# Input weights converted by their own loads, the norm's gain moved into the scaling of x, and a second bank for rotations

## The edit

The gain is no longer multiplied into the weights. It comes as a tile of 128 x 1024 float32, the row repeated on all partitions, and one `scalar_tensor_tensor` multiplies x by 1/rms and by it; before, that was a `tensor_scalar`. The weights come in 13 loads of 128 x 8 x 256 elements on GpSimd's queue, float32 in DRAM and bf16 in SBUF, straight into `w16`; each has a semaphore, TensorE waits for it, and the four staging tiles and both engines' scalings are gone. The first of these loads is issued at once, the other 12 after x's tile 1 has come. The bank of `va_ps` becomes a second `rot_ps`, and mixer A's V takes its turn in the ring of `pj_ps`. x's tiles 4 to 7 are now loaded after weight blocks 2 to 5 instead of after the projection groups 3 to 6, and the constants' semaphore is split, so that TensorE's first transposes wait for the identity alone.

```diff
-        w16=sb("w16", [128, 8, E_IN], BF16), gain_sb=sb("gain_sb", [128, 8], F32), gv=sb("gv", [128, 4], F32),
+        w16=sb("w16", [128, 8, E_IN], BF16), gainb=sb("gainb", [128, D], F32), gv=sb("gv", [128, 4], F32),
         ident_sb=sb("ident_sb", [128, 128], BF16),
-        wst=[sb(f"wst{i}", [128, 4, 256], F32) for i in range(NWS)],
         xs16=[sb(f"xs16_{i}", [128, D], BF16) for i in range(4)],
...
 
     def wait_pj_free(e, g):
 
-        x = PJ_GROUPS.index(GROUPS[g])
-        if x < NPJ:
+        if g < NPJ:
             return
-        n, kind, i = PJ_GROUPS[x - NPJ]
+        n, kind, i = GROUPS[g - NPJ]
         if kind == "qk":
             e.wait_ge(s_ta, chain(n, i) + 1)
         elif kind == "vb":
             e.wait_ge(s_vb, n * 4 + i + 1)
+        elif kind == "va":
+            e.wait_ge(s_va, n + 1)
         else:
             e.wait_ge(s_g16, n * 8 + i + 1)
 
     def pj(g):
-        return pj_ps[PJ_GROUPS.index(GROUPS[g]) % NPJ]
+        return pj_ps[g % NPJ]
 
     def wait_xsT(e, n):
         if n == 0:
...
             wait_pj_free(e, g)
             wait_xsT(e, n)
             if n == 0:
-                wait_scaled(e, 2 * wblock(col) + 1)
+                e.wait_ge(d_w[wblock(col)], 16)
             for dc in range(8):
                 i = e.matmul(pj(g)[:], lhsT=w16[:, dc, col:col + 128], rhs=xsT[n % 2][:, dc, :],
                              start=(dc == 0), stop=(dc == 7))
...
                 e.wait_ge(s_lnv, k - 1)
             e.matmul(ms_ps[k % 2][:], lhsT=bones_sb[:], rhs=sq16[k % NCH][:], start=True, stop=True).then_inc(s_ms, 1)
             e.wait_ge(s_qc, k + 1)
-            if k >= 1:
-                e.wait_ge(s_tb, k)
-            e.matmul(rot_ps[:], lhsT=rmat_sb[:], rhs=qc16[k % NCH][:], start=True, stop=True).then_inc(s_rot, 1)
+            if k >= 2:
+                e.wait_ge(s_tb, k - 1)
+            e.matmul(rot_ps[k % 2][:], lhsT=rmat_sb[:], rhs=qc16[k % NCH][:], start=True, stop=True).then_inc(s_rot, 1)
 
         def project_vb(n, g, j):
             wait_pj_free(e, g)
             if n == 0:
-                wait_scaled(e, 2 * wblock(C_VB + 256) + 1)
+                e.wait_ge(d_w[wblock(C_VB)], 16)
+                e.wait_ge(d_w[wblock(C_VB + 256)], 16)
             for dc in range(8):
                 i = e.matmul(pj(g)[:], lhsT=xsT[n % 2][:, dc, j * 128:(j + 1) * 128], rhs=w16[:, dc, C_VB:C_VB + 512],
                              start=(dc == 0), stop=(dc == 7))
             i.then_inc(s_pj, 1)
 
-        def project_va(n):
-            if n >= 1:
-                e.wait_ge(s_va, n)
+        def project_va(n, g):
+            wait_pj_free(e, g)
             for j in range(4):
                 for dc in range(8):
-                    i = e.matmul(va_ps[:, j, :], lhsT=xsT[n % 2][:, dc, j * 128:(j + 1) * 128],
+                    i = e.matmul(pj(g)[:, 128 * j:128 * j + 128], lhsT=xsT[n % 2][:, dc, j * 128:(j + 1) * 128],
                                  rhs=w16[:, dc, C_VA:C_VA + 128], start=(dc == 0), stop=(dc == 7))
             i.then_inc(s_pj, 1)
 
-        e.wait_ge(d_const, 5 * 16)
+        e.wait_ge(d_ident, 16)
         for j in range(4):
             e.wait_ge(s_xs16, j + 1)
             for c in range(8):
...
             elif kind == "vb":
                 project_vb(n, g, i)
             elif kind == "va":
-                project_va(n)
+                project_va(n, g)
             else:
                 project_fm(n, g, GATE[i])
 
...
             e.wait_ge(s_tr, j + 1)
             e.activation(out=xsT[0][:, :, j * 128:(j + 1) * 128], in_=tr_ps[j][:], func=AF.Copy).then_inc(s_x0, 1)
 
-        def scale_weights(h):
-
-            c0 = WCOLS[h // 2]
-            e.wait_ge(d_ws[h % NWS], 16 * (h // NWS + 1))
-            for x in range(4):
-                dc = 4 * (h % 2) + x
-                i = e.activation(out=w16[:, dc, c0:c0 + 256], in_=wst[h % NWS][:, x, :], func=AF.Identity,
-                                 scale=gain_sb[:, dc:dc + 1])
-            i.then_inc(s_wa, 1)
-
-        e.dma_start(out=ident_sb[:], in_=T["ident"]).then_inc(d_const, 16)
-        e.dma_start(out=gain_sb[:], in_=T["gain_pc"]).then_inc(d_const, 16)
+        e.dma_start(out=ident_sb[:], in_=T["ident"]).then_inc(d_ident, 16)
+        e.dma_start(out=gainb[:], in_=T["gain_b"]).then_inc(d_gain, 16)
         for k in (2, 3):
             load_x_tile(e, k)
         for j in range(4):
...
                     squares(4 * (n + 2) + i - 4)
 
     def vector(e):
-        def scale_weights(h):
-
-            c0 = WCOLS[h // 2]
-            if h == 0:
-                e.wait_ge(d_const, 5 * 16)
-            e.wait_ge(d_ws[h % NWS], 16 * (h // NWS + 1))
-            for x in range(4):
-                dc = 4 * (h % 2) + x
-                i = e.tensor_scalar(out=w16[:, dc, c0:c0 + 256], in0=wst[h % NWS][:, x, :],
-                                    scalar1=gain_sb[:, dc:dc + 1], scalar2=None, op0=ALU.mult)
-            i.then_inc(s_w, 1)
-
         def scale_x(k):
             e.wait_ge(s_rs, k + 1)
             if k >= 4:
...
                     e.wait_ge(s_tr, k - 3)
                 else:
                     e.wait_ge(d_xsT[(k // 4 - 1) % 2], 64 * (k // 8))
-            e.tensor_scalar(out=xs16[k % 4][:], in0=xt[k % NXT][:], scalar1=rstd[:, k:k + 1], scalar2=None,
-                            op0=ALU.mult).then_inc(s_xs16, 1)
+            if k == 0:
+                e.wait_ge(d_gain, 16)
+            e.scalar_tensor_tensor(out=xs16[k % 4][:], in0=xt[k % NXT][:], scalar=rstd[:, k:k + 1], in1=gainb[:],
+                                   op0=ALU.mult, op1=ALU.mult).then_inc(s_xs16, 1)
 
         def rotate_cos(n, g, i):
             k = chain(n, i)
...
             e.wait_ge(s_rot, k + 1)
             if k >= NCH:
                 e.wait_ge(s_tc, k - NCH + 1)
-            e.tensor_tensor(out=tb[k % NCH][:], in0=rot_ps[:], in1=sinb[n % 2][:], op=ALU.mult).then_inc(s_tb, 1)
+            e.tensor_tensor(out=tb[k % NCH][:], in0=rot_ps[k % 2][:], in1=sinb[n % 2][:], op=ALU.mult).then_inc(s_tb, 1)
 
         def normalise(n, i):
             k = chain(n, i)
...
             e.wait_ge(s_pj, g + 1)
             if n >= 1:
                 e.wait_ge(d_vast, 16 * n)
-            e.tensor_copy(out=vast[:], in_=va_ps[:]).then_inc(s_va, 1)
+            e.tensor_copy(out=vast[:], in_=pj(g)[:].rearrange("p (j e) -> p j e", j=4)).then_inc(s_va, 1)
 
         def keep_turned(j):
             e.wait_ge(s_tr, j + 1)
...
         scale_x(2)
         keep_turned(1)
         scale_x(3)
-        for h in range(4):
-            scale_weights(h)
-
-        weights_at = {0: (4, 5), 1: (6, 7), 3: (8, 9), 5: (10, 11), 6: (12, 13), 8: (14, 15), 9: (16, 17)}
         for g, (n, kind, i) in enumerate(GROUPS):
             after_chunk = g and GROUPS[g - 1][1] == "qk"
             if kind == "vb":
...
                 rotate_cos(n, g, i)
                 if i >= 3:
                     normalise(n, i - 3)
-                if n == 0:
-                    for h in weights_at.get(i, ()):
-                        scale_weights(h)
                 if 0 < n < NTB - 1 and i in (1, 3, 5, 7):
                     scale_x(4 * (n + 1) + i // 2)
             elif kind == "va":
...
     def gpsimd(e):
         w_view = T["w_in"].rearrange("(c p) e -> p c e", p=128)
 
-        def load_weights(h):
-            c0 = WCOLS[h // 2]
-            if h >= NWS:
-                wait_scaled(e, h - NWS)
-            e.dma_start(out=wst[h % NWS][:], in_=w_view[:, 4 * (h % 2):4 * (h % 2) + 4, c0:c0 + 256]).then_inc(d_ws[h % NWS], 16)
-
         def add(k):
             cs = k % NCH
             e.wait_ge(s_ta, k + 1)
...
             e.tensor_copy(out=kp16[x % NKP][:].rearrange("p (j a r) -> p r a j", a=NA, r=NR),
                           in_=o16[k % NSO][:].rearrange("p (r a j) -> p r a j", a=NA, r=NR)).then_inc(s_kp, 1)
 
-        for h in range(10):
-            if h == 2:
+        for b, c in enumerate(WCOLS):
+            if b == 1:
 
                 e.wait_ge(d_xt[1], 64)
-            load_weights(h)
-
-        weights_at = {0: (10, 11), 2: (12, 13), 4: (14, 15), 5: (16, 17), 7: (18, 19), 8: (20, 21), 9: (22,), 10: (23,),
-                      11: (24,), 12: (25,)}
+            e.dma_start(out=w16[:, :, c:c + 256], in_=w_view[:, :, c:c + 256]).then_inc(d_w[b], 16)
         for k in range(NTB * NQK):
             add(k)
-            for h in weights_at.get(k, ()):
-                load_weights(h)
 
             i = k % NQK
             for x in range(k - 4, k + 1) if i == NQK - 1 else (k - 4,):
...
                     store_qk(n, i - 5)
                 if n == 0 and 3 <= i < 7:
 
-                    e.wait_ge(s_pj, i + 1)
+                    e.wait_ge(d_w[2 + i - 3], 16)
                     load_x(4 + i - 3)
                 if 0 < n < NTB - 1 and i in (3, 5, 7, 9):
                     turn_x(4 * (n + 1) + (i - 3) // 2)
...
-    gain_pc = np.ascontiguousarray(f32(norm_gain).reshape(8, 128).T)
```

(25 more changed lines are left out.)

## The program it belongs to

```python
hdn = rmsnorm(x, norm_gain)                  # x * rsqrt(mean(x*x) + EPS) * gain, gain per feature of D=1024
proj = einsum("bsd,de->bse", hdn, w_in)      # 1024 x 3328
q_a, k_a, v_a, g_a, q_b, k_b, v_b, g_b = split(proj)   # widths 512 128 128 512 512 512 512 512
q, k = rope(rmsnorm(q, q_norm), pos), rope(rmsnorm(k, k_norm), pos)    # per head of 64, both mixers
o_a = banded_attention(q_a, k_a, v_a, 127, sinks) * silu(g_a)
o_b = dilated_attention(q_b, k_b, v_b) * silu(g_b)     # (128,1), (512,4), (2048,16)
out = x + concat(o_a, o_b) @ w_out
```

## Where the time went without the edit

| | before |
|---|---|
| median of 3 executions | 1018.47 us (1018.3 to 1019.42) |
| profiled execution, and its span | 1020.31 us, 1018.7 us |
| PE, DVE, ACT, POOL busy over the span | 814.7, 665.2, 644.4, 364.9 us |
| mean granted clock of TensorE, all cores | 0.925 to 0.943 |
| first projection matmul | 27.4 us |
| first square of block 1's chunk 0 | 128.7 us |
| mixer A's V of block 0 and of block 7 (first and last `vast`) | 107.1 and 519.5 us |
| last gate matmul of block 7 | 532.5 us |
| 0 to 110 us: software queue (only `wst<-w_in`) | 13.63 MB, 43.4% of 16 engines |
| 0 to 110 us: queue 1 (x, tables, stores) | 7.42 MB, 32.7% of 16 engines |
| 180 to 240 us: PE, DVE, ACT busy; granted clock | 53.78, 41.62, 42.32 us; 1.00 |
| 90 to 120 us: PE busy; granted clock; DMA share | 23.86 us; 0.83; 1.00 |

### Profiler output for the unedited kernel

The page is one execution under the profiler, slowest core; times in us unless marked ns, Lnnn a source line. Parts: engine busy times, 40 slices in busy tenths (PEclk is TensorE's granted clock), DMA queues, the critical chain, the costliest instruction groups (busy, mean ns, idle before and its releaser), DMA issues.

```text
span 1018.7 us, 23656 instructions; the slowest of 8 cores (995.5 to 1018.7 us)
## 1 busy us (share of the span) xinstructions
PE 814.7 (80%) x7456; PEld 434.5 (43%) x7456; DVE 665.2 (65%) x854; ACT 644.4 (63%) x982; POOL 364.9 (36%) x279
## 2 busy tenths in 40 slices
PE   1757789989898998989996777677667867896997
PEld 1223234334343433434444455555446655642443
DVE  1796279494957849495755568878668886832233
ACT  3537576866676686665758868888898987700000
POOL 1565047263554726355652552222441111100000
PEclk9987789999998999999998768888799997998999
DMA  7797926353552636335238797453668658079797
GB/s 189 194 242 196 206 47 171 100 135 109 125 156 59 161 98 137 107 66 158 73 104 218 184 228 194 128 148 97 165 182 217 177 146 196 3 233 316 223 309 240
DMA packets 178809, 163.95 MB, mean 161 GB/s; under 512 B 121344, under 2 KB 152064, under 8 KB 178176
## 3 DMA queue, kind: packets, MB, share of 16 engines
q1 hardware_dynamic: 156224, 116.24, 46.5%
q10 hardware_dynamic: 16032, 26.26, 7.5%
q0 software_dynamic: 6432, 19.93, 7.2%
HBM read 108.90 MB, written 48.23 MB: 154 GB/s over the span
## 4 chain that ended last, share of the span: by engine, by line
PE 35%; ACT 21%; issue 16%; DVE 13%; DMA 10%; ACTq 1%; POOL 1%; DVEq 1%; SPq 1%; POOLq 0%
PE pj_ps L265 16%; ACT Pb L885 6%; PE st_ps L1105 5%; PE ol_ps L1105 5%; DMA MTs<-Mx 4%; ACT junk L321 3%; PE ol_ps L820 3%; ACT qc L342 3%; DVE tot L941 2%; ACT sq L338 2%; DMA wst<-w_in 2%; DMA mt<-MTs 2%; DVE Pb L921 2%; DVE tb L456 2%; DVE acc L932 2%
## 5 line engine op out<-in xcount | busy, mean ns | idle before, releaser
L265 PE MATMUL pj_ps<-xsT,w 128*128 128x512 bf16 x1344 | 318.4, 393 | 6.3 <-DVE vst L471 2.7
L885 ACT ACTIVATE Pb<-st_ps 128x1024 bf16<-128x1024 f32 (+1 forms) x236 | 225.6, 1011 | 37.8 <-PE st_ps L759 36.6
L531 POOL TENSOR_TENSOR tc<-ta,tb 128x512 f32<-128x512 f32 x104 | 133.5, 1284 | 215.0 <-DVE tb L456 214.9
L820 PE MATMUL ol_ps<-Pb,V 128*64 128x128 bf16 (+1 forms) x1616 | 156.0, 254 | 61.6 <-DVE M L951 34.0
L265 PEld LDWEIGHTS pj_ps<-xsT,w 128*128 128x128 bf16 x1344 | 131.4, 100 | 170.8 <-issue 28.3
L448 DVE SCALAR_TENSOR_TENSOR ta<-pj_ps,gv,cosb 128x512 f32<-128x512 f32 x104 | 77.1, 741 | 133.2 <-ACT qc L342 133.2
L820 PE MATMUL ol_ps<-Pb,ones_sb 128*64 128x128 bf16 (+1 forms) x1616 | 153.2, 251 | 5.0 <-issue 5.0
L463 DVE TENSOR_TENSOR o<-tc,rinv 128x512 bf16<-128x512 f32 x104 | 143.4, 1389 | 0.9 <-ACT rinv L353 0.9
L921 DVE TENSOR_TENSOR Pb<-Pb,mask_b 128x1024 bf16<-128x1024 bf16 (+1 forms) x172 | 117.2, 701 | 39.4 <-ACT Pb L885 38.8
L820 PEld LDWEIGHTS ol_ps<-Pb,V 128*64 128x64 bf16 x1616 | 98.3, 120 | 101.0 <-issue 95.2
L759 PE MATMUL st_ps<-Qc,Kc 64*128 64x128 bf16 (+1 forms) x1616 | 108.4, 252 | 33.0 <-ACT Pb L885 31.4
(11 more groups left out here) (53 smaller groups left out, 916.9 us busy)
## 6 DMA issues: line engine op xcount, KB each, us to landing
x<-x SPq DMA_DIRECT2D x128, 128.0 KB, 5.0
out<-acc ACTq DMA_DIRECT2D x128, 128.0 KB, 4.7
xt<-x SPq DMA_DIRECT2D x120, 128.0 KB, 3.6
wst<-w_in POOLq DMA_DIRECT2D x26, 512.0 KB, 6.7
QTs<-o SPq DMA_DIRECT2D x64, 128.0 KB, 3.3
GTs<-g ACTq DMA_DIRECT2D x64, 128.0 KB, 2.5
Qc<-QTs SPq DMA_DIRECT2D x16, 512.0 KB, 7.7
Gc<-GTs SPq DMA_DIRECT2D x16, 512.0 KB, 5.9
```

The costliest lines, as they stand in the source:

```text
L265: i = e.matmul(pj(g)[:], lhsT=w16[:, dc, col:col + 128], rhs=xsT[n % 2][:, dc, :], start=(dc == 0), stop=(dc == 7))
L531: e.tensor_tensor(out=tc[cs][:], in0=ta[cs][:], in1=tb[cs][:], op=ALU.add).then_inc(s_tc, 1)
L820: i = e.matmul(at(ol[p, t, :]), lhsT=ones_sb[:] if t else v[h], rhs=pb[:, h, col:col + width], start=begin, stop=J.last and col + width == ...
L885: e.activation(out=Pb[k % NP][:, :, J.col0:], in_=st_ps[k % 2][:, :, J.col0:], func=AF.Exp).then_inc(s_exp, 1)
```

## Measured

The edit saved 3.0% of the run time.

The changed kernel takes 0.9695 of the time before (95% interval 0.9666 to 0.9723): 989.29 and 986.77 us, beside 1018.94 us, the median of four before. So about 31 us are gained, and 994 us were forecast.

A forecast was written before the change was run, and what follows sets the result against it. The weights were taken to hold back block 0, and VectorE to bound the later chunks. 1018.5 - 28 + 2 + 2 = 994 us, the second 2 being -18 and +20 nearly cancelling; range 976 to 1012 us in 8 of 10 cases.

The forecast's parts named there:

- Block 0: Projection stage's first block: without weight scaling and staging waits, block 1's first chunk comes at about 100 us, 28 us gained.
- the gain's load: At the start: loading 512 KB before x's tiles 2 and 3 costs 1 to 2 us.
- The reading of the trace before: First block: weights hold everything back, their last scaling starting at 106.9 us though PE starts its projections at 27.3 us.
- the landing of the last weights: First block: with x's loads beside the software queue, the last weights should land at 75 to 90 us.
- block 0's own work: First block: 226 matmuls and a VectorE-bound chain, about 88 us at full clock, some 93 at the 0.85 granted.
- Second bank: Later projection blocks: TensorE reaches the gates one chunk sooner, worth up to 3 us a block, -18 us in all.
- x's scaling: VectorE's chunk stretch: 2.2 to 2.5 us a tile, four a block, +3 to 4 us in six blocks, +20 in all.
- The way to a slower kernel: Converting transfers at half rate: last weights at 115 us or later, nothing gained in block 0, 1027 us; slower 0.11.

## Looking back

### Why the prediction was right, and where its terms were off

**Main cause.** Two gains and one loss make the 31 us. A second bank for the rotations, as the only change, shortens the time from the first to the last of mixer A's V (seven block periods) from 412.0 to 388.5 us; the whole kernel then takes 0.9825 of before, 18 us less (13 to 22). Weights that are converted by their own loads bring the first V of mixer A in block 0 from 105.0 to 87.2 us. The heavier scaling of x, with the norm's gain, gives 8.0 us back in the blocks; without it the kernel takes 0.9603 of before, 9 us less than the changed one. In median landmarks: -23.5 - 17.8 + 8.0 = -33.3 us, of 35.4 us by which the median span over the cores fell; the slowest core fell by about 31.

**Block 0: forecast -28 us, and +2 for the gain's load; measured -19.4 us at block 1's first chunk.** The reading of the trace before was right: the weights and their scaling held block 0. So was the landing of the last weights, forecast at 75 to 90 us and seen at about 82. The step that failed is that block 0's own work, 88 to 93 us, or that last landing would be the end of it. In the changed kernel stores of V held VectorE for 11.1 us and TensorE for 8.6 us in block 0. With twice the V and gate tiles and eight instead of six for q and k those waits went and the first V came 7.5 us sooner, but block 1 still began at 105.3 us, with TensorE waiting 3.8 to 11.7 us for the transposed tiles of x. So the stores' tiles are not the limit; that the transfers as a whole are is argued from these waits and from the counts below, and no run with fewer transfers shows it. Of the missing 9 us, 2.0 us are another term: block 0 scales eight tiles of x too, and the forecast priced the heavier operation for six blocks only. With the light one block 1 began at 104.8 us and not at 106.8. The gain's load cost nothing that shows: TensorE's first projection matmul starts at 24.6 us where it started at 24.7 (medians of the cores), with an earlier start of its transposes in the same change.

These are the DMA queues of the changed kernel in the first 110 us (packets, MB at the destination, packet time as a share of 16 engines):

```profile
q0 software_dynamic: 13520, 6.82, 53.3%
q1 hardware_dynamic: 9972, 10.30, 47.9%
q10 hardware_dynamic: 1824, 2.66, 11.2%
```

The weights are counted in bf16; in source bytes they are 13.63 MB as before, and all queues together moved 19.84 + 6.82 = 26.7 MB in 110 us where the kernel before moved 22.22. The shares add up to 112%, so packets of several queues overlap and a share here is not time of its own; for the software queue alone it rose from 43.4% to 53.3% at 3.6 times the packets, 13520 for 3744. With at most two loads under way, issued again between GpSimd's additions, the kernel took 7 us more and block 1 began at 111.2 us: 4 us of the start's gain come from issuing all loads at once, ahead of the additions, and 15 us from the rest. One part of the 4 us can be seen on VectorE. Its 13 products in block 0 took 20.8 us before, 13.1 us in the changed kernel and 19.0 us with the loads back between the additions; a product that takes 0.68 us alone took 5.75 us there, beside two additions, a load's issue and a copy of GpSimd. How much that costs and how much the shallower queue, is not separated. Nor was it tried how the 15 us divide between the 25 us of VectorE's scaling, ScalarE's 16 us, the loads' waits for staging tiles and the earlier loads of x's tiles 4 to 7.

**Second bank: forecast -18 us; measured -23.5 us in the blocks, -18 us (13 to 22) in the whole time.** The mechanism was right: TensorE waited up to 1.9 us for the one bank in a stretch where VectorE had no gap, and with two it reaches the gates sooner, so that VectorE idles less there (91.8 us instead of 107.6 from 90 to 440 us). The waits of the trace before were 20.1 us in 350, which is 3.4 us for a block of 60 us; the forecast rounded that to 3 and took six blocks at full worth, where seven periods each became 3.4 us shorter. The whole time agrees with the forecast; why it shows less than the blocks is open, as the kernel before was not profiled on the same chip. With the second bank left unused and everything else as changed, the seven periods took 417.1 us where the changed kernel takes 396.5, and the whole kernel 0.9911 of before where it takes 0.9695. That mixer A's V now takes a projection bank's turn plays no part that shows.

**x's scaling: forecast +18 to +20 us; measured +8.0 us (and +5.1 us, from 412.0 to 417.1, on one bank).** That it lies on the path was right: of 9.6 us of added work on VectorE 8.0 us appear in the blocks. The mis-sized term was the duration: 2.2 to 2.5 us a tile were forecast, 1.83 us measured, against 1.43 to 1.45 for the light form. The forecast scaled the product `o`, a mean of 1350 ns for half the elements. Alone that product takes 0.68 us; the rest of the mean is delay beside GpSimd's work, which the forecast scaled with the element count. The trace before has a tile of the light form beside GpSimd's copy (GpSimd, then VectorE; start and us):

```profile
263.98 2.82 POOL L538 COPY kp<-o 128x512 bf16<-128x512 bf16 x1
264.50 2.84 DVE L437 TENSOR_SCALAR xs<-xt,rstd 128x1024 bf16<-128x1024 f32 x1
```

and here is one that meets GpSimd's shorter addition:

```profile
192.40 1.27 POOL L531 TENSOR_TENSOR tc<-ta,tb 128x512 f32<-128x512 f32 x1 [13.54 <-DVE tb L456]
...
192.77 1.46 DVE L437 TENSOR_SCALAR xs<-xt,rstd 128x1024 bf16<-128x1024 f32 x1
```

The changed kernel has a tile beside the addition, one beside nothing and one beside the copy:

```profile
229.14 1.27 POOL L481 TENSOR_TENSOR tc<-ta,tb 128x512 f32<-128x512 f32 x1 [10.96 <-DVE tb L419]
229.51 1.98 DVE L400 SCALAR_TENSOR_TENSOR xs<-xt,rstd,gainb 128x1024 bf16<-128x1024 f32 x1
...
238.48 1.28 DVE L400 SCALAR_TENSOR_TENSOR xs<-xt,rstd,gainb 128x1024 bf16<-128x1024 f32 x1
...
244.40 2.85 POOL L488 COPY kp<-o 128x512 bf16<-128x512 bf16 x1
244.93 2.81 DVE L400 SCALAR_TENSOR_TENSOR xs<-xt,rstd,gainb 128x1024 bf16<-128x1024 f32 x1
```

Alone the new form takes 1.28 us where the old took 0.75; beside the addition 1.98 where the old took 1.46. Beside GpSimd's copy of 2.8 us both take 2.8 us and end half a microsecond after the copy, the heavier one no later. So one tile of the four in a block costs nothing more, and the other three pay 0.5 us each: that is the 9.6 us of six blocks. The Trainium skill, "SBUF — State Buffer", section "Who interferes with whom", describes a pair of ports that VectorE and GpSimd share: a VectorE operation in a fast mode over two ports, or with two inputs in SBUF while GpSimd reads SBUF, and a GpSimd operation exclude each other for the whole instruction. The rows above agree in that VectorE's operation ends after GpSimd's each time. They do not show a full exclusion: behind the copy only 0.49 us were left for a form that takes 1.28 us alone. No run here isolates the port, and why the copy hides the heavier form is open.

**The sum.** -28, -18, +20 and +2 gave -24 us; -17.8 to -19.4, -23.5 and +8.0 were measured. The gain at the start was put too high and the loss too high by more; the errors had opposite signs, so 994 us came closer to 988 than the terms deserved, and that is luck. The way to a slower kernel, converting transfers at half the rate, did not happen: the last weights landed at about 82 us and not at 115. Its 1027 us do not follow from the terms either: with nothing gained in block 0 they give 1018.5 - 18 + 20 + 2 = 1022.5 us.

### What to carry to other kernels

A bank or tile for which an engine waits one or two microseconds, tens of times, in a stretch where another engine never rests, is worth a second one: here it gave 23.5 us in the blocks (18 us of the whole time), about as much as the removal of 41 us of weight scaling from two engines, which brought the first V of mixer A 20 us sooner where x was scaled by the light form. Before pricing a heavier VectorE operation look at its minimum and its maximum: here the instance whose light form already took as long as the GpSimd copy beside it cost nothing more, and the price was the difference of the minima for the others. And when a staged load becomes a direct one, look at who else uses the DMA engines: here the stores and the next block's input were the next to wait.

### What was not expected of the hardware

VectorE's `scalar_tensor_tensor` over 1024 float32 elements from two SBUF tiles took 1271 to 2818 ns, the `tensor_scalar` that it replaces 740 to 2857 ns: minima far apart, maxima within 40 ns. The converting loads made 13520 packets instead of 3744 for the same 13.63 MB of source and took 53.3% instead of 43.4% of the engines' packet time in the first 110 us, yet with them, x and the stores, 26.7 MB of source bytes moved in that time, 242 GB/s, where the kernel before moved 202 GB/s. And a VectorE product of 0.68 us took 5.75 us beside a run of GpSimd's additions, a load's issue and a copy.
